# Decay matrices of a hybrid decoder step: the causal mask of the first 128 tokens added in PSUM by TensorE, and the exponential taken from there with a bias

## The chip, the cores and the metric

The kernel runs on one core of a Trainium2 chip. The metric is the device time of one execution in microseconds (us). It was timed in 3 runs, and one further execution was recorded with the profiler; all rows below come from that one.

## The reference

One decoder layer works on 256 prompt tokens and 8 sample tokens of width 2048 (264 columns in all): a SwiGLU feed-forward block, a mixer, a second SwiGLU block, and a final norm, all in float32. The mixer has two halves, an RG-LRU recurrence and a state-space (SSD) group with 16 heads, worked in two chunks of 128 tokens. The change concerns the decay matrix inside a chunk:

```
dA_cs = cumsum(dt * A)                      # per head, over the 128 tokens of a chunk
diff  = dA_cs[l] - dA_cs[s]                 # 128 x 128 per head
Lmat  = exp(where(s <= l, diff, -inf))      # causal
M     = (C B^T) * Lmat
y     = M @ (x*dt) + (state term, second chunk only)
```

## The kernel before

The five engines run hand-ordered programs that meet only at semaphores. Nearly all the time TensorE works through weight pieces: a piece is 4 blocks of 128 rows by 256 columns. For each piece ScalarE writes its rounded high part (`w_hi`, line 664), VectorE the remainder (`w_lo`, line 973), and TensorE does 24 matmuls of 264 columns with them (lines 1603 to 1605). The weights come by DMA from SyncE's queue into `raw`.

Every program walks the same steps. A step `j` of a segment is two pieces on TensorE, while ScalarE and VectorE prepare pieces `2j+3` and `2j+4`; after its pieces, each engine does the small tasks that belong to the step. In the mixer's segments `lru` (16 steps, r = 0 to 15) and `z` (r = 16 to 23) these tasks are:

- the heads in pairs, `item` k = 0 to 7 for the first 128 tokens (r = 4 to 11) and k = 8 to 15 for the second (r = 15 to 22). TensorE's `bcast(k)` (line 1719) writes the cumulative sums of two heads, the same in all partitions, into PSUM bank `b5`; VectorE's `item_decay(k)` (line 1223) subtracts the per-partition sum `cst` and clips at 0, into `dmat` (a view of `xdec`); ScalarE's `item_exp(k)` (line 757) takes the exponential in place; VectorE's `item_m(k)` (line 1234) multiplies by the masked C B product `cbm` (its upper part is zero); one step later TensorE's `y_item(k)` (line 1730) multiplies with the tokens, and VectorE's `item_y(k)` (line 1242) adds that to `xbc`;
- the RG-LRU half: every 4 steps (t = r // 4) ScalarE drains two feature tiles (`conv_first`, lines 737 to 745), VectorE convolves them (`conv_half`, lines 1166 to 1175), TensorE multiplies them with the gate weights (`gates`, lines 1765 and 1766, at r = 4t+2 and 4t+3, each waiting for its `conv_half`), ScalarE takes tanh, exp, tanh and square root (lines 765, 851, 855, 857), and VectorE scans (lines 1344 to 1353);
- the sample tokens' states on GpSimd (lines 621 to 630), four items in every 4 steps, spread by TensorE (line 1750, `col_rows`, at r = 4t and 4t+1) and copied by ScalarE (line 785, `spread_b`, `spread_c`); VectorE sums each item (line 1248).

On TensorE a step's order is: two pieces, `y_item`, `bcast`, then `col_rows` or `gates`. On ScalarE: two `w_hi`, `item_exp`, then the other tasks. On VectorE: two `w_lo`, `item_decay`, `item_y`, `item_m`, then the convolution or scan.

The functions that the change touches, and their callers:

Of the kernel before, what the change touches and what calls it, by code (L numbers as in the profile page):

```python
# [21 lines left out]
F32 = mybir.dt.float32  # L22
F32R = mybir.dt.float32r
ALU = mybir.AluOpType
ACT = mybir.ActivationFunctionType
AX_X = mybir.AxisListType.X

P = 128
# [3 lines left out]
NB = 8  # L32
# [10 lines left out]
KW = W // P  # L43
NHEAD = 16
# [99 lines left out]
def build(nc, ins, outs):  # L144
    with ExitStack() as ctx:
# [37 lines left out]
        def layout(entries):  # L183
# [26 lines left out]

        (xbc, out_l, cin, cfull, cval, xdt, xdec, btok, cbm, s0, s0t, state, spread_b, spread_c,
         gates_w, th, rec, dA, spt, sp2, sp3, sp4, lam2, half_b, exp_a, cst, decl, tot, cdf, dfeat,
         dts_f, dcs_f, xsdt, zs) = layout([
            ("xbc", [P, KX, COLS], F32),
            ("out_l", [P, KW, COLS], F32),
            ("cin", [P, 2, 2, CPAD], F32), ("cfull", [P, 2, COUT], F32),
# [9 lines left out]
            ("cst", [P, 2, NHEAD], F32), ("decl", [P, 2, NHEAD], F32), ("tot", [P, NHEAD], F32),  # L226
            ("cdf", [P, KW], F32), ("dfeat", [P, KW], F32),
            ("dts_f", [P, KW, NB], F32), ("dcs_f", [P, KW, NB], F32), ("xsdt", [P, KW, NB], F32),
            ("zs", [P, KW, NB], F32)])
        prod_even = (ntile[:, 2:4, :].rearrange("p a n -> p (a n)")  # L230
                     .rearrange("p (b n) -> p b n", n=NSTATE))
        prod = [prod_even, part2.rearrange("p a n -> p (a n)")[:, 0:512].rearrange("p (b n) -> p b n", n=NSTATE)]
# [333 lines left out]
        def _(pool):  # L566
# [11 lines left out]
            pool.wait_ge(piece_used, 8 * S_XBC)  # L578
            pool.memset(outcol[:, OUT_ROWS:], 0.0)
            pool.memset(spt[:, :], 0.0)  # L580
            pool.memset(cin[:, :, :, 0:CW - 1], 0.0).then_inc(mix_init, 1)
            pool.memset(gates_w[:, :, :, :], 0.0).then_inc(gates_zero, 1)

# [70 lines left out]
        def _(act):  # L654
# [96 lines left out]

            def item_exp(k):

                act.wait_ge(d_ready, k + 1)
                if k >= 8:
                    A(cexp, b5[:, 0:2 * P].rearrange("p (j n) -> p j n", j=2), ACT.Exp).then_inc(cexp_raw, 1)
                A(dmat[:, k % 2, :, :], dmat[:, k % 2, :, :], ACT.Exp).then_inc(e_ready, 1)
# [207 lines left out]
        def _(dve):  # L965
# [261 lines left out]
            def item_m(k):  # L1227
                c, t = k // 8, k % 8
                g = t // 4
                if k >= 8:  # L1230
                    dve.wait_ge(cexp_raw, k - 7)
                    TT(cexp, cexp, xbc[:, 10 + g, c * P:(c + 1) * P].unsqueeze(1).to_broadcast([P, 2, P]), ALU.mult)
                dve.wait_ge(e_ready, k + 1)
                TT(dmat[:, k % 2, :, :], dmat[:, k % 2, :, :],
                   cbm[:, g, :].unsqueeze(1).to_broadcast([P, 2, P]), ALU.mult).then_inc(m_ready, 1)

# [13 lines left out]
            def dve_tasks(kind, t, j, s, o_, e_):  # L1250
# [3 lines left out]
                if kind == "xbc":  # L1254
# [32 lines left out]
                    if u == 8:  # L1287
                        dve.wait_ge(cs_spread, 1)
                        ch.link(dve.tensor_copy(cst[:, :, :], b7[:, 0:32].rearrange("p (c h) -> p c h", c=2)))
                        TT(decl[:, :, :], b7[:, 32:64].rearrange("p (c h) -> p c h", c=2), cst[:, :, :],  # L1290
                           ALU.subtract).then_inc(decl_sub, 1)
                    if u == 9:
# [13 lines left out]
                if kind in ("lru", "z"):  # L1306
                    r = u + (16 if kind == "z" else 0)
                    if r == 0:
                        dve.wait_ge(xbc_ready, 6)
                        dve.wait_ge(samp_placed, 1)  # L1310
                        TT(xsdt[:, :, :], xbc[:, 0:KW, NT:COLS], dts_f[:, :, :], ALU.mult).then_inc(samp_placed, 1)
                    if r == 1:
                        prep(0)
                    if 4 <= r <= 11:
                        item_decay(r - 4)
                    if 15 <= r <= 22:
                        item_decay(r - 7)
                    if 5 <= r <= 12:
                        item_y(r - 5)
                    if 16 <= r <= 23:  # L1320
                        item_y(r - 8)
                    if 4 <= r <= 11:
                        item_m(r - 4)
                    if 15 <= r <= 22:
                        item_m(r - 7)
                    if r == 13:
                        prep(1)
                    if r == 14:

                        dve.wait_ge(st_made, 3)  # L1330
                        dve.wait_ge(st_placed, 4)
                        ch.link(TT(s0[:, :, :], s0[:, :, :], cdf[:, :].unsqueeze(2).to_broadcast([P, KW, P]), ALU.mult))
                        TT(s0[:, 0:4, :], s0[:, 0:4, :], b5[:, :].rearrange("p (t n) -> p t n", n=P), ALU.add)
                        TT(s0[:, 4:8, :], s0[:, 4:8, :], b6[:, :].rearrange("p (t n) -> p t n", n=P),
                           ALU.add).then_inc(prep_done, 1)
# [184 lines left out]
        def _(pe):  # L1520
# [185 lines left out]
            def bcast(k):  # L1706

                c, t = k // 8, k % 8
                if k == 0:
                    pe.wait_ge(st_placed, 4)  # L1710
                else:
                    pe.wait_ge(d_ready, k)
                if k == 8:
                    pe.wait_ge(prep_done, 3)
                if k > 8:
                    pe.wait_ge(cexp_raw, k - 8)
                for j in range(2):
                    h = 2 * t + j
                    last = MM(b5[:, j * P:(j + 1) * P], dA[:, c, h:h + 1].to_broadcast([P, P]), tri[:, :],
                              start=True, stop=True)  # L1720
                last.then_inc(bc_made, 1)

            def y_item(k):
# [221 lines left out]
```

## Time and profile before

| | |
|---|---|
| median of 3 runs | 2209.46 us (2209.19 to 2210.94) |
| profiled execution, its own time | 2208.22 us |
| its span | 2206.5 us |
| TensorE busy | 2135.2 us, 97% |
| VectorE busy | 1208.8 us, 55% |
| ScalarE busy | 857.1 us, 39% |
| GpSimd busy | 126.9 us, 6% |

Times of rows are from the start of the span. Busy shares are means over stages of different kinds; the items of the first 128 tokens lie between 1081.32 and 1154.41 us, those of the second between 1185.53 and 1246.49 us.

### The profile page before, as it was taken

What the parts mean: (1) busy time and instruction counts of PE and PEld (TensorE: products, weight loads), DVE (VectorE), ACT (ScalarE), POOL (GpSimd) and SP (SyncE); (2) the same over time, 40 slices, a digit from 0 to 9 for tenths busy, and PEclk for the clock granted to TensorE, in tenths of its full rate; (3) what the DMA queues carried; (4) which work ended last, traced back from release to release, by engine and by line L of the source; (5) the groups of instructions that cost most, each with busy time, mean ns of one, the idle gap of its engine ahead of it and who ended that gap; (6) DMA issues with size and microseconds to landing.
All of it is one profiled execution on the core that took longest, in us unless ns stands there. A gap on an engine that the chain in (4) does not pass through costs nothing.

```text
span 2206.5 us, 39959 instructions
## 1 busy us (share of the span) xinstructions
PE 2135.2 (97%) x17397; PEld 1978.6 (90%) x17397; DVE 1208.8 (55%) x1668; ACT 857.1 (39%) x1050; POOL 126.9 (6%) x146
## 2 busy tenths in 40 slices
PE   6999999999999999989998899999999999999998
PEld 4888889888989889979888898999999999999998
DVE  4355575444444445577789867444444444445565
ACT  3433333333333333356555434333333333333332
POOL 0000000000000000011684000000000000000000
PEclk8999999999999999999999999999999999999999
DMA  9988896878888877746554375875577777755453
GB/s 355 327 299 293 283 318 222 321 277 315 305 311 306 311 277 274 242 142 207 158 172 150 119 242 175 289 251 200 172 248 278 276 267 248 261 179 169 157 167 121
DMA packets 394269, 534.17 MB, mean 242 GB/s; under 512 B 13031, under 2 KB 357999, under 8 KB 375407
## 3 DMA queue, kind: packets, MB, share of 16 engines
q1 hardware_dynamic: 371792, 519.28, 68.3%
q10 hardware_dynamic: 22303, 12.33, 1.9%
q8 instruction: 138, 2.26, 0.4%
q14 instruction: 36, 0.29, 0.0%
HBM read 524.37 MB, written 7.19 MB: 241 GB/s over the span
## 4 chain that ended last, share of the span: by engine, by line
PE 89%; DVE 5%; DMA 1%; ACT 1%; issue 1%; POOL 1%; SPq 1%; ACTq 0%; DVEq 0%; POOLq 0%
PE main L1603 23%; PE main L1604 23%; PE main L1605 23%; PE b L1538 5%; PE main L1669 4%; PE main L1671 4%; PE main L1670 4%; DVE w_lo L973 2%; PE b L1548 1%; PE b L1561 1%; DMA first<-in_w_ada 1%; SPq L513 1%; PE b L1525 0%; DMA ada<-in_w_ada 0%; DVE rec L1349 0%
## 5 line engine op out<-in xcount | busy, mean ns | idle before, releaser
L973 DVE TENSOR_TENSOR w_lo<-raw,w_hi 128x1024 fp32r<-128x1024 f32 (+2 forms) x720 | 797.8, 1115 | 900.5 <-ACT w_hi L664 899.1
L664 ACT ACTIVATE w_hi<-raw 128x1024 fp32r<-128x1024 f32 (+2 forms) x720 | 684.9, 956 | 1080.4 <-PE main L1605 920.5
L1603 PE MATMUL main<-h_hi,w_hi 128*128 128x264 f32 x2960 | 854.1, 289 | 18.7 <-DVE h_lo L1068 8.0
L1604 PE MATMUL main<-h_lo,w_hi 128*128 128x264 f32 x2960 | 846.6, 286 | 0.0
L1605 PE MATMUL main<-h_hi,w_lo 128*128 128x264 f32 x2960 | 845.1, 286 | 0.0
L1603 PEld LDWEIGHTS main<-h_hi,w_hi 128*128 128x128 f32 x2960 | 562.6, 190 | 45.9 <-issue 27.5
L1604 PEld LDWEIGHTS main<-h_lo,w_hi 128*128 128x128 f32 x2960 | 561.3, 190 | 0.5
L1605 PEld LDWEIGHTS main<-h_hi,w_lo 128*128 128x128 f32 x2960 | 560.8, 189 | 0.0
L1603 PE MATMUL main<-act_hi,w_hi 128*128 128x264 f32 x1408 | 403.4, 286 | 0.0
L1605 PE MATMUL main<-act_hi,w_lo 128*128 128x264 f32 x1408 | 400.4, 284 | 0.0
L1604 PE MATMUL main<-act_lo,w_hi 128*128 128x264 f32 x1408 | 399.9, 284 | 0.0
L1603 PEld LDWEIGHTS main<-act_hi,w_hi 128*128 128x128 f32 x1408 | 264.7, 188 | 20.1 <-issue 17.6
L1604 PEld LDWEIGHTS main<-act_lo,w_hi 128*128 128x128 f32 x1408 | 265.3, 188 | 0.0
L1605 PEld LDWEIGHTS main<-act_hi,w_lo 128*128 128x128 f32 x1408 | 264.6, 188 | 0.0
L1669 PE MATMUL main<-h_hi,w_hi 128*128 128x264 f32 x704 | 205.6, 292 | 5.1 <-DVE w_lo L973 4.7
L1671 PE MATMUL main<-h_hi,w_lo 128*128 128x264 f32 x704 | 200.6, 285 | 0.0
L1670 PE MATMUL main<-h_lo,w_hi 128*128 128x264 f32 x704 | 200.5, 285 | 0.0
L1669 PEld LDWEIGHTS main<-h_hi,w_hi 128*128 128x128 f32 x704 | 133.5, 190 | 28.9 <-issue 24.0
L1670 PEld LDWEIGHTS main<-h_lo,w_hi 128*128 128x128 f32 x704 | 133.8, 190 | 0.0
L1671 PEld LDWEIGHTS main<-h_hi,w_lo 128*128 128x128 f32 x704 | 133.3, 189 | 0.0
L1538 PE MATMUL b<-ada,cT 128*32 128x512 f32 x1024 | 122.2, 604 | 2.6 <-DVE mods L995 2.5
L1538 PEld LDWEIGHTS b<-ada,cT 128*32 128x32 f32 x1024 | 28.5, 109 | 56.8 <-issue 48.1
(262 smaller groups left out, 993.9 us busy)
## 6 DMA issues: line engine op xcount, KB each, us to landing
raw<-in_w_up SPq DMA_DIRECT2D x132, 1024.0 KB, 5.3
ada<-in_w_ada SPq DMA_DIRECT2D x112, 1024.0 KB, 9.1
raw<-in_w_down SPq DMA_DIRECT2D x96, 768.0 KB, 5.0
raw<-in_w_up SPq DMA_DIRECT2D x88, 512.0 KB, 5.3
raw<-in_w_in SPq DMA_DIRECT2D x36, 1024.0 KB, 5.3
ada<-in_w_ada_f SPq DMA_DIRECT2D x32, 1024.0 KB, 8.8
ada<-in_w_ada SPq DMA_DIRECT2D x56, 512.0 KB, 7.6
raw<-in_w_down SPq DMA_DIRECT2D x32, 512.0 KB, 7.8
```

What stands on the lines that cost most here:

```text
L513: sp.dma_start(quarter_slot(i)[:, v], quarter_columns(0, i, v)).then_inc((ada_landed, first_landed)[i // 4][i % 4], 16)
L664: A(split_view(w_hi, m, kind), raw_piece(m, kind), ACT.Copy).then_inc(hi_done, 1)
L973: TT(split_view(w_lo, m, kind), raw_piece(m, kind), split_view(w_hi, m, kind).bitcast(F32), ALU.subtract).then_inc(lo_done, 1)
L1538: last = MM(b4[32 * j:32 * j + 32, :], cT[:, k, :], ada[:, k % 4, j * 512:(j + 1) * 512], start=k == 0, stop=k == KD - 1, tile_position=(0 ...
L1548: last = MM(b4[32 * j:32 * j + 32, 0:PAIR], cT[:, 2 * i + kk, :], quarter_slot(slot)[:, j // 2, kk, (j % 2) * PAIR:(j % 2 + 1) * PAIR], st ...
L1561: last = MM(b7[32 * j:32 * j + 32, :], cT[:, i, :], ada[:, n % 4, j * 512:(j + 1) * 512], start=i == 0, stop=i == KD - 1, tile_position=(0 ...
L1603: MM(out, wh, hi[:, k, :], start=k == 0, stop=False)
L1604: MM(out, wh, lo[:, k, :], start=False, stop=False)
L1605: last = MM(out, wl, hi[:, k, :], start=False, stop=k == total - 1)
L1669: MM(out, wh, h_hi[:, k, :], start=kk == 0, stop=False)
L1670: MM(out, wh, h_lo[:, k, :], start=False, stop=False)
L1671: last = MM(out, wl, h_hi[:, k, :], start=False, stop=kk == 3)
```

## The change

For the first 128 tokens (k = 0 to 7) `item_decay` is gone. `bcast` adds a second matmul for each head, of the identity with a constant matrix `later` (0 where a token may be seen, -1e30 where it comes later), into the same PSUM region. `item_exp` then reads `b5` directly, in two instructions of 128 columns, each with the head's negated sum `ncs` as bias. The clip at 0 is thereby left out for these items. Semaphores follow: `bcast` waits for `e_ready` where it waited for `d_ready`, and `item_exp` waits for `bc_made`. The items of the second 128 tokens are as they were.

```diff
             pool.memset(outcol[:, OUT_ROWS:], 0.0)
             pool.memset(spt[:, :], 0.0)
+            ch.link(pool.memset(later[:, :], 0.0))
+            ch.link(pool.affine_select(out=later[:, :], in_=later[:, :], compare_op=ALU.is_ge, fill=-1e30,
+                                       base=0, pattern=[[1, P]], channel_multiplier=-1))
...
             def item_exp(k):
 
-                act.wait_ge(d_ready, k + 1)
+                t = k % 8
+                if k < 8:
+                    act.wait_ge(bc_made, k + 1)
+                    if k >= 2:
+                        act.wait_ge(y_made, k - 1)
+                    for j in range(2):
+                        A(dmat[:, k % 2, j, :], b5[:, j * P:(j + 1) * P], ACT.Exp,
+                          bias=ncs[:, 2 * t + j:2 * t + j + 1]).then_inc(e_ready, 1)
+                    return
+                act.wait_ge(d_ready, k - 7)
...
-                dve.wait_ge(e_ready, k + 1)
+                dve.wait_ge(e_ready, 2 * k + 2 if k < 8 else k + 9)
...
+                        TS(ncs[:, :], cst[:, 0, :], -1.0, None, ALU.mult)
...
-                    if 4 <= r <= 11:
-                        item_decay(r - 4)
...
-                    pe.wait_ge(d_ready, k)
+                    pe.wait_ge(*((e_ready, 2 * k) if k <= 8 else (d_ready, k - 8)))
...
                     last = MM(b5[:, j * P:(j + 1) * P], dA[:, c, h:h + 1].to_broadcast([P, P]), tri[:, :],
-                              start=True, stop=True)
+                              start=True, stop=c == 1)
+                    if c == 0:
+                        last = MM(b5[:, j * P:(j + 1) * P], ident[:, :], later[:, :], start=False, stop=True)
```

TensorE, the small tasks of step r = 5 (`y_item(0)`, `bcast(1)`, `col_rows(3)`), before:

```order
L1730 MATMUL b<-xdec,xdt 64x128 [waits m_ready]
L1730 MATMUL b<-xdec,xdt 64x128
L1719 MATMUL b<-tri,dA 128x128 [waits d_ready]
L1719 MATMUL b<-tri,dA 128x128
L1750 MATMUL b<-ident,xbc 128x128 [waits spread_done]
```

The same place now:

```order
L1743 MATMUL b<-xdec,xdt 64x128 [waits m_ready]
L1743 MATMUL b<-xdec,xdt 64x128
L1730 MATMUL b<-tri,dA 128x128 [waits e_ready]
L1733 MATMUL b<-later,ident 128x128
L1730 MATMUL b<-tri,dA 128x128
L1733 MATMUL b<-later,ident 128x128
L1763 MATMUL b<-ident,xbc 128x128 [waits spread_done]
```

Two matmuls stand ahead of `col_rows` (and, at r = 6, 7, 10 and 11, ahead of `gates`), in each of eight steps.

ScalarE in step r = 5, from its second `w_hi` to the next step's first, before:

```order
L664 ACTIVATE w_hi<-raw 128x1024 [waits piece_used,w_landed3]
L774 DMA state<-in_state_ssm 128x4x128 [waits st_out2,st_prod]
L779 DMA out_ssm_sample<-state 128x4x128 [waits st_new]
L757 ACT_TABLE_LOAD
L757 ACTIVATE xdec<-xdec 128x256 [waits d_ready]
L737 ACTIVATE cin<-main 128x2x256 [waits conv_ready,captured,piece_used]
L738 ACTIVATE cin<-main 128x2x8
L745 ACTIVATE cfull<-cin,small 128x288 [waits conv_ready,hist_ready,drained_even]
L745 ACTIVATE cfull<-cin,small 128x288
L785 ACTIVATE spread_c<-b 128x512 [waits st_prod,col_spread]
```

Now:

```order
L667 ACTIVATE w_hi<-raw 128x1024 [waits piece_used,w_landed3]
L786 DMA state<-in_state_ssm 128x4x128 [waits st_out2,st_prod]
L791 DMA out_ssm_sample<-state 128x4x128 [waits st_new]
L763 ACT_TABLE_LOAD
L763 ACTIVATE xdec<-b,ncs 128x128 [waits bc_made]
L763 ACTIVATE xdec<-b,ncs 128x128
L740 ACTIVATE cin<-main 128x2x256 [waits conv_ready,captured,piece_used]
L741 ACTIVATE cin<-main 128x2x8
L748 ACTIVATE cfull<-cin,small 128x288 [waits conv_ready,hist_ready,drained_even]
L748 ACTIVATE cfull<-cin,small 128x288
L797 ACTIVATE spread_c<-b 128x512 [waits st_prod,col_spread]
```

One exponential has become two, and they wait for TensorE's semaphore in place of VectorE's; the table loads and the DMA issues stand where they stood.

VectorE in step r = 5, from `w_lo` to the first half of the convolution, before:

```order
L973 TENSOR_TENSOR w_lo<-raw,w_hi 128x1024 [waits hi_done] x2
L1223 TENSOR_SCALAR xdec<-b,cst 128x128 [waits bc_made]
L1223 TENSOR_SCALAR xdec<-b,cst 128x128
L1242 SCALAR_TENSOR_TENSOR xbc<-xbc,dfeat,b 128x128 [waits y_made]
L1234 TENSOR_TENSOR xdec<-xdec,cbm 128x256 [waits e_ready]
L1166 SCALAR_TENSOR_TENSOR cfull<-cin,small,cfull 128x288 [waits conv0_ready,gate_made,ix_ready]
```

Now:

```order
L985 TENSOR_TENSOR w_lo<-raw,w_hi 128x1024 [waits hi_done] x2
L1254 SCALAR_TENSOR_TENSOR xbc<-xbc,dfeat,b 128x128 [waits y_made]
L1246 TENSOR_TENSOR xdec<-xdec,cbm 128x256 [waits e_ready]
L1178 SCALAR_TENSOR_TENSOR cfull<-cin,small,cfull 128x288 [waits conv0_ready,gate_made,ix_ready]
```

The two subtractions are gone, here and in the seven other steps.

## Rows read from the trace of the kernel before

**Rows 1.** The page: span, busy times, and the chain that ended last

```profile
span 2206.5 us, 39959 instructions
PE 2135.2 (97%) x17397; PEld 1978.6 (90%) x17397; DVE 1208.8 (55%) x1668; ACT 857.1 (39%) x1050; POOL 126.9 (6%) x146
PE 89%; DVE 5%; DMA 1%; ACT 1%; issue 1%; POOL 1%; SPq 1%; ACTq 0%; DVEq 0%; POOLq 0%
```

**Rows 2.** Stretches: from:to, length, busy of PE, PEld, DVE, ACT, POOL, granted clock, DMA

```profile
1096.99:1109.25 12.26, 9.43 (x62) 8.55 (x61) 11.43 (x17) 6.13 (x10) 9.63 (x11) 0.86 0.63 197
1109.25:1116.97 7.72, 7.72 (x62) 7.28 (x61) 4.94 (x8) 4.69 (x9) 7.49 (x8) 1.00 0.52 163
...
1134.18:1146.63 12.45, 9.63 (x61) 8.75 (x60) 11.63 (x16) 6.13 (x10) 10.89 (x12) 0.86 0.64 198
...
1081.32:1154.41 73.09, 66.05 (x494) 61.61 (x492) 63.46 (x87) 41.96 (x62) 52.14 (x46) 0.95 0.56 173
1154.41:1197.05 42.64, 35.16 (x256) 33.06 (x255) 36.73 (x41) 22.12 (x33) 30.59 (x25) 0.92 0.48 144
1197.05:1246.49 49.44, 49.44 (x423) 47.27 (x424) 42.78 (x75) 28.09 (x42) 0.34 (x2) 1.00 0.53 162
```

**Rows 3.** Timeline of TensorE: its idle times in the stretch

```profile
1100.89 1.22 PE L1765 MATMUL b<-cval,gates_w 128*128 128x264 f32 x2 [2.83 <-DVE cval L1175]
...
1131.08 0.39 PE L1603 MATMUL main<-h_hi,w_hi 128*128 128x264 f32 x1 [1.29 <-DVE w_lo L973]
...
1138.08 1.17 PE L1765 MATMUL b<-cval,gates_w 128*128 128x264 f32 x2 [2.82 <-DVE cval L1175]
...
1173.96 2.05 PE L1696 MATMUL b<-btok,xdec 128*128 128x128 f32 x16 [2.13 <-DVE xdec L1215]
```

**Rows 4.** The chain that ended last, from 1094 us on: start, length, what

```profile
1094.97 0.53 DVE xdec L1223 x2
...
1097.31 0.53 DVE cfull L1166
...
1112.55 0.85 ACT th L765 x2
...
1117.48 0.96 ACT w_hi L664
```

**Rows 5.** Waits of all engines, 1081.32 to 1157.95 us: total, times, longest

```profile
ACT xdec L757 <- DVE xdec L1223: 30.8, 8, 6.1
...
DVE w_lo L973 <- ACT w_hi L664: 7.5, 3, 3.9
...
DVE xdec L1234 <- ACT xdec L757: 2.1, 8, 0.5
DVE cfull L1166 <- ACT cfull L745: 1.8, 2, 0.9
```

**Rows 6.** Timeline of TensorE: `bcast(0)` and the work behind it

```profile
1081.32 0.61 PE L1719 MATMUL b<-tri,dA 128*128 128x128 f32 x4
1081.77 1.06 PE L1750 MATMUL b<-ident,xbc 128*128 128x128 f32 x8
```

**Rows 7.** Single lines: durations in ns, min/median/max

```profile
L756 ACT ACTIVATE xdec<-b x8: 384/384/386, 1192.0 to 1241.5; 128x256 f32<-128x256 f32 x8
...
L738 ACT ACTIVATE cin<-main x10: 187/192/200, 975.3 to 1163.6; 128x16 f32<-128x16 f32 x10
...
L1349 DVE TENSOR_TENSOR_SCAN rec<-part,th x8: 659/692/1717, 1089.2 to 1204.7; 128x256 f32<-128x256 f32 x8
```

**Rows 8.** Timeline of ScalarE and VectorE, steps r = 11 and 12

```profile
1151.70 0.42 ACT L757 ACTIVATE xdec<-xdec 128x256 f32<-128x256 f32 x1 [5.29 <-DVE xdec L1223]
1152.03 0.83 ACT L765 ACTIVATE th<-b,half_b 128x264 f32<-128x264 f32 x2
...
1157.95 2.94 DVE L973 TENSOR_TENSOR w_lo<-raw,w_hi 128x1024 fp32r<-128x1024 f32 x2 [3.90 <-ACT w_hi L664]
```

**Rows 9.** Timeline of TensorE: `gates(5)`, at the end of step r = 11

```profile
1148.00 0.61 PE L1766 MATMUL b<-cval,gates_w 128*128 128x264 f32 x2
```

More of the change, by code:

```diff
@@ L212, in build @@
          gates_w, th, rec, dA, spt, sp2, sp3, sp4, lam2, half_b, exp_a, cst, decl, tot, cdf, dfeat,
-         dts_f, dcs_f, xsdt, zs) = layout([
+         dts_f, dcs_f, xsdt, zs, later, ncs) = layout([
             ("xbc", [P, KX, COLS], F32),
@@ L228, in build @@
             ("dts_f", [P, KW, NB], F32), ("dcs_f", [P, KW, NB], F32), ("xsdt", [P, KW, NB], F32),
-            ("zs", [P, KW, NB], F32)])
+            ("zs", [P, KW, NB], F32), ("later", [P, P], F32), ("ncs", [P, NHEAD], F32)])
         prod_even = (ntile[:, 2:4, :].rearrange("p a n -> p (a n)")
```

## Prediction

> **What bounds the kernel now.** I read the page first. TensorE is busy 97% of the span, and 89% of the chain that ended last lies on it [rows 1]: matmuls added anywhere may cost their full length, and work taken from another engine is worth something only where TensorE waits. So the next view is the busy time by stretches. The eight steps with the items of the first 128 tokens, 1081.32 to 1154.41, take 73.09 us, of which TensorE is busy 66.05; the next 42.64 us are looser still (35.16 busy); from 1197.05 on TensorE has no gap at all [rows 2]. The reader is to see that this part of the mixer is the one place near the change where TensorE is late.
>
> A step without a wait takes 7.72 us (r = 7), while r = 6 takes 12.26 and r = 10 takes 12.45 [rows 2]. TensorE's timeline gives the reason: in both, `gates` waits 2.83 and 2.82 us for VectorE's convolution, and there is a wait of 1.29 us for `w_lo` between them [rows 3]. The two long gaps cost more than themselves: the granted clock of their steps is 0.86 as a mean, against 1.00 in a step without gap [rows 2], so part of what follows the gap ran at 1.2 GHz. Of the 4.54 us that r = 6 takes more than r = 7, only 2.83 is the gap. Behind the gap of 1.29 us the first matmul takes 0.39 us, where the two behind each long gap take 1.22 and 1.17 [rows 3]; I count no such loss for it.
>
> Who makes VectorE late? The chain that ended last leaves TensorE in this stretch. It runs over `item_decay`, the convolution, ScalarE's tanh, `w_hi`, then `w_lo` [rows 4]. The waits say the same from the other side: ScalarE's exponential waits 30.8 us in eight times for `item_decay`, up to 6.1 at once; VectorE waits 2.1 us for the eight exponentials, 1.8 us in two times for `cfull`, and 7.5 us in three times for `w_hi` [rows 5]. ScalarE runs in order: while it waits for `item_decay`, the drain of the convolution's input, the copy `spread_c` for GpSimd, the tanh behind `gates` and the next `w_hi` stand behind it.
>
> **The change part by part.** All sums start from the profiled execution (2208.22 us).
>
> TensorE gains 16 matmuls of 128x128 in float32. The four records of `bcast(0)` are two such matmuls, and the next work starts 0.45 us later [rows 6]. So 0.45 us an item, 3.6 us for eight, all exposed where TensorE is not waiting. This is the upper end while the clock is full; at half the clock it would be 7.2. The lower end is 0, if each falls into a wait. I take 3.6.
>
> VectorE loses 16 subtractions. A pair holds its chain for 0.53 us [rows 4], so 4.2 us in eight steps, and the waits for the exponential, 2.1 us, go too: ScalarE can now do it when `bcast` is done, which is while VectorE still works at its two `w_lo`. The wait for `cfull`, 1.8 us, goes as well, since the drain stood behind the exponential. In all 8.1 us of VectorE's path.
>
> ScalarE has two exponentials of 128 columns from PSUM for one of 256. The nearest rows are reads of PSUM with 256 columns, 0.384, and 16 columns, 0.192 us [rows 7]; 128 columns lie between, about 0.28, and with a bias somewhat more: two take 0.4 to 0.8 us, I take 0.6, against 0.42 before [rows 8]. The 0.2 us more are hidden in the 30.8 us that ScalarE waited; without that cover they would cost 1.6 us. The Trainium skill, ScalarE: Activation LUTs, section "What ACT_TABLE_LOAD costs", makes an activation with a bias pointer about 280 ns and 0.833 ns an element, with 93 ns of overlap between neighbours. By that, as an estimate, a pair takes 0.68 us, and the sum stays as it is while the wait covers it; the rows here have no exponential of 128 columns to test it.
>
> The rest costs nothing: the two GpSimd instructions for `later` come at the mixer's start, far ahead of the first item, in an engine that is busy 6% of the span [rows 1]. `ncs` is one small VectorE instruction. The new wait `y_made` of `item_exp` is for a matmul that TensorE has done before the `bcast` that the exponential also needs. The new wait `e_ready` of `bcast(k)` is for an exponential of the step before, over 7 us old if ScalarE isn't late. Only if ScalarE were late by a whole step would `gates`, `col_rows` and the weight matmuls queue behind it.
>
> Now the walk. On TensorE eight steps without waits take 8 x 7.72 = 61.8 us, so 11.3 of the 73.09 are lost now. With the added matmuls it could be at most 11.3 - 3.6 = 7.7 us earlier at 1154.41. The first long gap closes: VectorE is earlier there by two items (1.06), two waits for the exponential (0.5 and 0.2, from the 2.1 in eight) and one for `cfull` (0.9), 2.7 us; TensorE comes 3 x 0.45 = 1.35 later, so 4.0 against a gap of 2.83 [rows 3]. Thereafter TensorE runs ahead by what it lost, and reaches the second one, at r = 10, earlier by what was lost until there, 11.3 less the second gap and its slow clock (2.8 and 1.7), so 6.8, less seven items' matmuls (3.2): 3.6 us. VectorE by then has saved six items' subtractions (3.2), and waits of 1.6 and 1.8, but one pair of `w_lo` that lay beside an idle GpSimd will lie beside a busy one. A scan takes 0.69 us or 1.72 by whether GpSimd works beside it [rows 7], so I take 1.1 off: 5.5. TensorE therefore still waits 2.8 + 3.6 - 5.5 = 0.9 us there, and its lead at the end of the steps is 7.7 - 0.9 = 6.8 us.
>
> What decides the rest is the tail of step r = 11. TensorE's last `gates` matmul starts at 1148.00 and is 0.61 long [rows 9], but ScalarE takes the tanh behind it only at 1152.03, since it is held by the exponential, which waited 5.29 us for `item_decay` [rows 8]. That is 3.4 us of holding, gone when the exponential needs TensorE alone. Tanh, exp, tanh, square root and `w_hi` follow, and VectorE waits 3.90 us for that `w_hi` [rows 8]. So VectorE's restart at 1157.95 moves by 6.8 + 3.4 = 10.2 us. From there to 1197 the path is VectorE's own: TensorE waits for it at 1173.96 [rows 3], is busy 35.16 of 42.64 us [rows 2], and nothing there is changed; the 10.2 us pass through. From 1197.05 on TensorE is without a gap [rows 2] and hands them to the end. Sum: 2208.22 - 10.2 = 2198.0; the median of the runs lies 1.24 us above the profiled time, so 2199.3 against 2209.46. Bounds of the terms: a second gap of 0 gives 11.1 off, one of 2.8 with the slow clock again (1.7) gives 10.2 - 1.9 - 1.7 = 6.6 off.
>
> **The rivals.** Given back to GpSimd (A): GpSimd is busy 52.14 of 73.09 us [rows 2]; `spread_c` will come earlier, and its five vector instructions then lie over other VectorE work. If three more operations of VectorE's path are lengthened by 1.1 us each, the gain is 10.2 - 3.3 = 6.9; if the second gap stays long for it, 6.6, as above. I put this case at 4.4 to 8 us off, about 6.5: time 2203.0. For it: the lengths of one and the same scan. Against: the total of GpSimd's work is unchanged. The Trainium skill, SBUF — State Buffer, says VectorE and GpSimd share a port pair as an exclusive lock, so that one blocks fully. The scan's rows agree; by that rule each meeting costs up to a whole instruction, which is this rival's mechanism.
>
> No net effect (B): VectorE's relief is taken by another wait, GpSimd's sums (line 1248) or `w_hi`, for which it already waits 7.5 us [rows 5], and only the gaps shrink by as much as the matmuls cost. The gain is 0 to 4.4 us, time 2207. Against it: the exponential's hold on ScalarE stands ahead of exactly that `w_hi`.
>
> Slower (C): the added matmuls lie ahead of `gates` in its queue, hence ahead of tanh, square root and `w_hi`. If the gaps are set by something that isn't moved, the 3.6 us are paid: 2213.1; if the steps also fall to the half clock, 7.2: 2216.7. It decides from the point at which the relief is worth less than 3.6 us. The 30.8 us of waits speak against it.
>
> That the change doesn't do what it says I exclude: the order of the programs shows the subtractions gone.
>
> **How the numbers follow.** This kernel's measurement tells about 0.2%, 4.4 us, from no change. Forecast (8 to 13 us faster): 0.55. A (4.4 to 8 faster): 0.27. B (within 4.4 either way): 0.13. C beyond 4.4 slower: 0.05. The likeliest case gives 2199.3. Its own range is 2196.5 to 2201.5. The range for 8 in 10 takes the forecast's case and most of A: 2196.0 to 2205.5. Faster is 0.82, same 0.13, slower 0.05.
>
> **What would show it.** In the new trace: no wait of `gates` near 2.8 us at r = 6, and a granted clock of 1.00 in that step; a wait of 0 to 2 us at r = 10; `bcast` with eight records and 0.9 us to the next work; ScalarE's tanh of r = 11 within 0.2 us of its matmul; VectorE's restart for r = 12 about 10 us earlier, and the same shift at 1197. The prediction is wrong if ScalarE turns out to be held by another semaphore, if `w_lo` in this stretch is longer than the mean of now, or if the 10 us at 1157.95 shrink before 1197.

## The result, and the profile after

The changed kernel takes **2205.50 us** (median of 15 runs, 2204.05 to 2207.67), the kernel before 2210.54 us on the same chip (15 runs, 2209.19 to 2212.14). The ratio is 0.9977, with a 95% interval of 0.9970 to 0.9984: 5.0 us faster, where 10.2 were forecast. The median lies at the very edge of the range given for 8 in 10 (2196.0 to 2205.5) and outside the forecast's own (2196.5 to 2201.5). The kernel before stood at medians from 2208.3 to 2211.0 us on the chips of this study, so ratios are compared below, not absolute times.

The page of the changed kernel, against [rows 1]:

```profile
span 2205.1 us, 40025 instructions
PE 2137.5 (97%) x17429; PEld 1982.2 (90%) x17429; DVE 1207.7 (55%) x1653; ACT 859.9 (39%) x1058; POOL 123.9 (6%) x148
```

The two profiled executions differ by 1.4 us only, less than the medians. The start of the mixer's items came 3.6 us later in the new one (1084.88 for 1081.32), almost all of it behind a transfer of `ada` at 327 us, for which TensorE waited 2.98 us where it had waited 1.43, with a stretch at the half clock behind it. That has nothing to do with the change. So the stretches are compared by their lengths, not their times. Here they are, with the columns of [rows 2]:

```profile
1100.82:1113.09 12.27, 9.84 (x66) 8.96 (x65) 11.99 (x17) 3.48 (x6) 7.29 (x12) 0.86 0.61 188
1113.09:1121.31 8.22, 8.22 (x65) 7.78 (x64) 2.54 (x5) 6.33 (x11) 7.83 (x7) 1.00 0.60 180
1137.64:1147.62 9.98, 8.43 (x66) 7.82 (x65) 9.84 (x11) 3.48 (x6) 9.67 (x12) 1.00 0.52 156
1084.88:1157.29 72.41, 67.17 (x527) 63.57 (x525) 64.05 (x71) 47.69 (x74) 54.20 (x49) 0.98 0.59 178
1157.29:1195.01 37.72, 33.33 (x256) 31.97 (x255) 35.97 (x41) 18.21 (x28) 25.53 (x22) 0.95 0.51 155
1195.01:1244.57 49.56, 49.56 (x421) 47.25 (x420) 42.79 (x75) 28.91 (x43) 0.34 (x2) 1.00 0.52 163
```

The eight steps take 72.41 us for 73.09, and the stretch behind them 37.72 for 42.64. The reader is to see one number above all: VectorE has 16 instructions fewer in the eight steps (71 for 87), and is busy 64.05 us where it was busy 63.46. The subtractions took over 4 us, and its busy time did not fall at all. The idle times of TensorE, to be held against [rows 3]:

```profile
1104.78 1.22 PE L1778 MATMUL b<-cval,gates_w 128*128 128x264 f32 x2 [2.43 <-issue]
...
1140.72 0.68 PE L1778 MATMUL b<-cval,gates_w 128*128 128x264 f32 x2 [1.55 <-issue]
...
1150.40 0.68 PE L1778 MATMUL b<-cval,gates_w 128*128 128x264 f32 x2 [1.26 <-issue]
...
1175.61 0.68 PE L1778 MATMUL b<-cval,gates_w 128*128 128x264 f32 x2 [0.92 <-issue]
```

The wait ahead of `gates` at r = 6 stayed, 2.43 us, with the same half clock behind it (the pair takes 1.22 us and its step has a granted clock of 0.86). The second has shrunk to 1.55, and there is a third at r = 11. The profile names no releaser for these waits ("issue"), but VectorE's timeline shows one: the first three each end 0.1 us behind the end of a convolution, at 1104.68, 1140.63 and 1150.30. Here is that of r = 5:

```profile
1091.95 3.14 DVE L1360 TENSOR_TENSOR_SCAN rec<-part,th 128x256 f32<-128x256 f32 x2
...
1098.17 0.34 DVE L1254 SCALAR_TENSOR_TENSOR xbc<-xbc,dfeat,b 128x128 f32<-128x128 f32 x1
1098.42 1.27 DVE L1246 TENSOR_TENSOR xdec<-xdec,cbm 128x256 f32<-128x256 f32 x1
1099.62 2.50 DVE L1178 SCALAR_TENSOR_TENSOR cfull<-cin,small,cfull 128x288 f32<-128x288 f32 x2
1102.15 1.37 DVE L1185 SCALAR_TENSOR_TENSOR cval<-cin,small,cfull 128x256 f32<-128x256 f32 x1
1103.45 1.23 DVE L1187 SCALAR_TENSOR_TENSOR cval<-cin,small,cfull 128x8 f32<-128x8 f32 x1
```

In the kernel before the same four kinds of instruction took 0.43, 1.14, 1.38 and 1.00 us in that step, 3.95 together (the fence below is of the kernel before). Now they take 6.37 (the fence above). The scans of r = 4, in its first line, are lengthened too: 3.14 us for the pair, 1.27 before.

```profile
1095.97 0.43 DVE L1234 TENSOR_TENSOR xdec<-xdec,cbm 128x256 f32<-128x256 f32 x1 [0.23 <-ACT xdec L757]
1097.31 1.14 DVE L1166 SCALAR_TENSOR_TENSOR cfull<-cin,small,cfull 128x288 f32<-128x288 f32 x2 [0.92 <-ACT cfull L745]
1098.49 1.38 DVE L1173 SCALAR_TENSOR_TENSOR cval<-cin,small,cfull 128x256 f32<-128x256 f32 x1
1099.79 1.00 DVE L1175 SCALAR_TENSOR_TENSOR cval<-cin,small,cfull 128x8 f32<-128x8 f32 x1
```

GpSimd's timeline of the changed kernel stands right beside them. Each of its instructions is as long as one of VectorE's, and they alternate:

```profile
1097.97 1.44 POOL L633 TENSOR_TENSOR ntile<-state,spread_c 128x512 f32<-128x512 f32 x1 [3.43 <-ACT spread_c L797]
1099.36 1.23 POOL L624 TENSOR_TENSOR state<-state,dcs_f 128x512 f32<-128x512 f32 x1
1100.67 1.14 POOL L628 TENSOR_TENSOR part<-spread_b,xsdt 128x512 f32<-128x512 f32 x1
1101.88 1.36 POOL L630 TENSOR_TENSOR state<-state,part 128x512 f32<-128x512 f32 x1
1103.32 1.33 POOL L633 TENSOR_TENSOR part<-state,spread_c 128x512 f32<-128x512 f32 x1
```

An instruction of VectorE on 8 columns takes 1.23 us there; its shortest record in this kernel is 0.22. `item_y` at 1098.17, with one of its tensors in PSUM, keeps its 0.34. The Trainium skill, SBUF — State Buffer, section "Who interferes with whom", makes it an exclusive lock on a shared pair of ports: a VectorE instruction with two inputs in SBUF contends with a GpSimd instruction that reads SBUF, one with at most one input there does not, outside the modes that use both pairs of ports. The trace agrees: `item_m` and the convolution are lengthened, `item_y` is not.

Why did the burst get there? It begins with `spread_c`, which ScalarE copies behind the exponential. The exponential no longer waits for VectorE, and GpSimd's product begins at 1097.97, 13.1 us after the first `bcast`. Before, it began at 1098.31, 17.0 us after it, when `item_m` was through and the convolution half through. The end of that convolution did not move by it: it lay 19.5 us behind the first `bcast` before and lies 19.8 behind it now.

### The profile page after: what moved, and what is told of

Its sections match the earlier page's. It is cut to its first block, busy times and chain, and to the rows that moved or that the text cites. A ratio compares the mean times of both kernels' runs of the same rounds, so it can differ in the third digit from the quotient of the medians.

```text
span 2205.1 us, 40025 instructions
## 1 busy us (share of the span) xinstructions
PE 2137.5 (97%) x17429; PEld 1982.2 (90%) x17429; DVE 1207.7 (55%) x1653; ACT 859.9 (39%) x1058; POOL 123.9 (6%) x148
## 4 chain that ended last, share of the span: by engine, by line
PE 92%; DVE 4%; DMA 2%; issue 1%; SPq 1%; ACT 1%; ACTq 0%; DVEq 0%
PE main L1614 24%; PE main L1615 23%; PE main L1616 23%; PE b L1549 5%; PE main L1680 4%; PE main L1682 4%; PE main L1681 4%; PE b L1559 1%; DVE w_lo L985 1%; DMA ada<-in_w_ada 1%; PE b L1572 1%; DMA first<-in_w_ada 1%; SPq L513 1%; PE b L1730 0%; PE b L1536 0%
```

## The experiments

Each kernel was timed in turn with the kernel before on one chip, which gives its ratio. In the table, "eight steps" is the stretch from the first `bcast` to the eighth `y_item` (at r = 12), VectorE's busy time is that of this stretch, and "region" goes from the first `bcast` to the last `y_item` (r = 23), by the starts in the timelines; all in us. The ratios of e2, e3 and e11 to e13 rest on 4 or 5 executions, the others on 9 to 15.

```
kernel                       ratio   95% interval      eight steps  VectorE  region
before                       -       -                 73.09        63.46    165.10
after                        0.9977  0.9970 to 0.9984  72.41        64.05    159.69
e2 before, light GpSimd      0.9906  0.9892 to 0.9919  61.35        43.99    141.95
e3 after, light GpSimd       0.9918  0.9905 to 0.9932  64.92        39.92    145.51
e4 after, F32R mask          0.9978  0.9969 to 0.9986  72.12        64.50    159.36
e5 before + 16 matmuls       1.0001  0.9992 to 1.0010  73.42        63.44    165.63
e6 after + 16 subtractions   0.9998  0.9989 to 1.0007  76.90        70.56    165.37
e7 after - 16 matmuls        0.9978  0.9969 to 0.9987  72.06        64.56    159.31
e8 after, conv. first        0.9989  0.9980 to 0.9998  74.48        67.18    162.47
e9 before, conv. first       1.0023  1.0013 to 1.0032  78.48        66.74    169.81
e10 after, burst held        0.9978  0.9969 to 0.9987  67.63        58.08    158.81
e11 after, sums later        0.9962  0.9949 to 0.9974  66.58        62.08    155.40
e12 after, both              0.9957  0.9944 to 0.9971  66.89        61.88    155.63
e13 e12, F32R mask           0.9955  0.9942 to 0.9967  65.87        61.93    154.59
e14 before, sums later       0.9985  0.9976 to 0.9994  72.55        62.55    161.59
e15 after + 16 sums          0.9978  0.9969 to 0.9987  72.70        65.48    159.95
e16 after, ScalarE held      1.0019  1.0010 to 1.0028  76.17        58.21    168.31
```

**Without GpSimd's load.** GpSimd's four instructions of a sample item, and VectorE's sum of it, work on 8 of 128 columns; most of the recurrence of the sample tokens is left out.

```
-  pool.tensor_tensor(pr, st, spread_c[:, :, :], ALU.mult)
+  pool.tensor_tensor(pr, st, spread_c[:, :, 0:8], ALU.mult)   # and so for the other three
```

> The kernel before, with GpSimd's four vector instructions for each of the 16 sample items cut from 128 to 8 columns, and VectorE's sums too (most of the sample state's update is left out; all transfers stay). It is the base for the next run. Both theories: faster than before, by 3 to 10 us, since VectorE's instructions are no longer lengthened and its sums no longer wait.

> The changed kernel with the same cut of GpSimd's work and of the sums. Contention theory: without GpSimd the change does what was forecast, so this is more below the light kernel before than 5 us, or it runs at TensorE's own pace of 8.17 us a step, with no wait before gates. Rival (matmuls): the difference between the two light kernels stays at 5 us or falls, with the waits at r = 6 and 10 still near 2 us.

Measured: 2187.39 us for the kernel before and 2189.84 for the changed one, by their ratios 21 and 18 us off, far more than the 3 to 10 expected. The stretches of the two, before and changed:

```profile
1082.85:1144.20 61.35, 61.35 (x494) 58.52 (x492) 43.99 (x87) 45.30 (x66) 19.81 (x46) 1.00 0.67 211
```

```profile
1080.43:1145.35 64.92, 64.92 (x526) 62.09 (x525) 39.92 (x71) 47.68 (x74) 17.95 (x46) 1.00 0.65 200
```

TensorE has no gap in either, and the changed one runs at its own pace of 8.17 us a step. Here VectorE gets its 4.07 us back in full (43.99 to 39.92), they are worth nothing, and the change costs the 3.6 us of its matmuls (61.35 to 64.92; in the medians 2.45). So the change has a value only while GpSimd makes TensorE wait. From these rows VectorE's busy time grows by 19.5 us when GpSimd's load is there in the kernel before (63.46 less 43.99), and by 24.1 in the changed one. Part of both is the shortened sum, the same in the two. The changed kernel's growth is 4.7 us larger, about as much as was taken off.

**The matmuls.** One experiment adds them alone to the kernel before (with a tile of zeros), one makes them cheaper in the changed kernel, one leaves them out of it (there `ncs` holds the sums without the minus, and the decays are left out of the result).

```
+  if c == 0:
+      last = MM(b5[...], ident[:, :], never[:, :], start=False, stop=True)
```

> The kernel before, with the 16 added matmuls alone (they add a tile of zeros, so the values stay). Theory 1, VectorE's chain beside GpSimd decides when TensorE may go on: the waits ahead of the gates products shrink by what the matmuls take (3 x 0.45 us up to r=6, 4 x 0.45 us up to r=10), and the total is 0 to 1.5 us over the kernel before (2209.5 to 2211.5). Rival, TensorE sets every stretch: 8 x 0.45 = 3.6 us over it, about 2213.

```
+  MM(b5[:, 0:2 * P]..., ident_r[:, :], later_r[:, :]..., start=True, stop=False)   # F32R, both heads
-  last = MM(b5[...], ident[:, :], later[:, :], start=False, stop=True)
```

> The changed kernel with the mask added by one matmul of 256 columns in the rounded float32 format for each pair of heads, ahead of the two bcast matmuls, where it is two float32 matmuls of 128 columns now. A matmul of 264 columns in that format takes 0.12 us of TensorE in the weight stream, so the mask costs 0.12 to 0.2 us an item for 0.45. Contention theory: 0.5 to 2 us faster than the changed kernel. Rival (matmuls): 2 to 2.7 us faster.

```
-  last = MM(b5[...], ident[:, :], later[:, :], start=False, stop=True)
+  bias=ncs[...], scale=0.0
```

> The changed kernel without the 16 added matmuls; the exponential has scale 0 and the bias of the sums, so its values are finite and the decays are left out of the result, with the same instructions on ScalarE. Theory 1, VectorE beside GpSimd decides: like the F32R form, the 3.6 us of matmuls come back as waits ahead of the gates products (4 us and more at r=6, with a half clock behind), 0.5 to 2 us under the changed kernel, 2203.5 to 2205. Rival, the matmuls are paid in full: 3.6 us under it, about 2202.

Measured: ratio 1.0001 with them alone, 0.9978 with the cheap form and 0.9978 without them, against 0.9977 for the changed kernel. The added matmuls cost nothing here that the runs can tell (each ratio is known to some 0.001, 2 us). With them alone, a step is 8.17 instead of 7.72 us, but the waits of `gates` give it back:

```profile
1099.60 0.68 PE L1768 MATMUL b<-cval,gates_w 128*128 128x264 f32 x2 [2.10 <-issue]
...
1136.78 0.68 PE L1768 MATMUL b<-cval,gates_w 128*128 128x264 f32 x2 [2.38 <-issue]
```

They were 2.83 and 2.82 [rows 3]; with the gap of 1.29 for `w_lo` gone too, the eight steps are 0.3 us longer, not 3.6. The granted clock of both steps is 0.86, as before. Without the matmuls in the changed kernel these waits are 2.41 and 3.16, both with a lower clock in the step (0.86 and 0.75), and the eight steps are 0.35 us shorter. The rival, matmuls that are paid in full, falls. Theory 1 has it that the time comes back as waits, and it does; but at r = 6, where it had said 4 us and more, nothing grew (2.43 in the changed kernel), and of the 0.5 to 2 us off the total nothing is seen. The cheap form missed its 0.5 to 2 us in the same way.

**The subtractions put back.** Two on a constant tile ahead of each item in the changed kernel:

```
+  if 4 <= r <= 11:
+      for _ in range(2):
+          ch.link(TS(spare[:, :], tri[:, :], cst[:, 0, 0:1], 0.0, ALU.subtract, ALU.min))
```

> The changed kernel with 16 subtractions put back on VectorE, from a constant in SBUF into a spare tile that nothing reads, two ahead of each item; ScalarE keeps its way without a wait on them. Theory 1, the gain is the work taken off VectorE: 4 to 6 us over the changed kernel, at or above the kernel before (2209.5 to 2211.5). Rival, the gain is ScalarE's earlier start (no hold by a wait on VectorE): within 1.5 us of the changed kernel, 2205.5 to 2207.

```profile
1081.28:1158.18 76.90, 68.51 (x527) 64.64 (x525) 70.56 (x86) 48.30 (x75) 55.23 (x49) 0.96 0.56 171
```

Measured: ratio 0.9998, all of the gain is gone. That looked like proof that the gain is the work taken off VectorE (theory 1), but it is not: the records of the added instructions are 1058 ns as a median, up to 1332, where the subtractions from PSUM had taken 332 to 351. From SBUF to SBUF they are stretched beside GpSimd themselves, though they read one tensor only, so this run put back far more than was removed. It shows how dear two such instructions a row are, and leaves the cause of the gain open.

**The same with instructions that GpSimd does not stretch**, and the fourth corner: ScalarE held as before, without the work.

```
+  for n in (2 * r - 8, 2 * r - 7):                      # e15, at the same place, 4 <= r <= 11
+      dve.tensor_reduce(spare[:, 3 * n:3 * n + 3], tri[:, 0:64]..., AX_X, ALU.add)
```

> The subtractions put back in another form, since on constants in SBUF they took 1.06 us each as a median beside GpSimd, where those from PSUM had taken 0.34: now two sums of 192 columns with one input ahead of each item in the changed kernel, a kind of instruction that kept its length beside GpSimd so far (0.68 us for 512 columns), some 0.35 us each. Theory 1, the gain is VectorE's relief: all or nearly all of the 5 us is gone, ratio 0.999 to 1.001, and VectorE is busy 3 to 5 us more in the eight steps. Rival, the gain is ScalarE's earlier start and the former run only showed its own dear instructions: ratio 0.9975 to 0.9985.

```
+  dve.tensor_reduce(spare[:, r - 4:r - 3], tri[:, 0:8], AX_X, ALU.add).then_inc(d_ready, 1)   # e16
...
+  act.wait_ge(d_ready, k + 1)                           # ahead of the exponential
```

> The changed kernel with ScalarE held as in the kernel before and nothing of VectorE's work back: ScalarE's exponential of the first eight items also waits for a sum of 8 columns on VectorE that stands where item_decay stood. With the run before (VectorE's work back, ScalarE free: 0.9978) this makes the fourth corner. Theory 2, the gain is ScalarE's earlier start, of which the tanh's 3.4 us at r = 11 is the main part: it is gone, ratio 0.9988 to 1.0003, and VectorE's restart for r = 12 is back at 75 to 77 us behind the first bcast. Theory 1, VectorE's relief brings it: 0.9972 to 0.9982.

Measured: 0.9978 with the work back (2206.70 us, the kernel before 2211.01 on that chip), and 1.0019 with the hold back (2212.58 for 2209.11). With the run that adds the matmuls to the kernel before, that gives four corners:

```
                     subtractions' time on VectorE    without it
ScalarE held         1.0001 (e5)                      1.0019 (e16)
ScalarE free         0.9978 (e15)                     0.9977 (after)
```

Theory 1 falls. The 16 added sums have the length of the removed subtractions (335 to 352 ns a record), and cost nothing: the ratios differ by 0.0001, known to some 0.001, and VectorE's restart for r = 12 lies 72.9 us behind the first `bcast` for 72.6. The hold alone (e16 against the changed kernel, which differ in that wait and a sum of 8 columns) costs 0.0042, 9 us, more than the whole gain. The two runs of the upper row differ in more than VectorE's time: the one has one exponential for a pair of heads, the other two. In VectorE's timeline of the run with the added sums one sees why they cost nothing, against the fence of the changed kernel above:

```profile
1097.62 0.60 DVE L1331 TENSOR_REDUCE spare<-tri 128x3 f32<-128x192 f32 x2
1098.14 0.34 DVE L1254 SCALAR_TENSOR_TENSOR xbc<-xbc,dfeat,b 128x128 f32<-128x128 f32 x1
1098.39 0.75 DVE L1246 TENSOR_TENSOR xdec<-xdec,cbm 128x256 f32<-128x256 f32 x1
1099.06 2.51 DVE L1178 SCALAR_TENSOR_TENSOR cfull<-cin,small,cfull 128x288 f32<-128x288 f32 x2
1101.61 1.37 DVE L1185 SCALAR_TENSOR_TENSOR cval<-cin,small,cfull 128x256 f32<-128x256 f32 x1
1102.90 1.22 DVE L1187 SCALAR_TENSOR_TENSOR cval<-cin,small,cfull 128x8 f32<-128x8 f32 x1
```

The pair of added sums takes 0.52 us ahead of `item_y`, and `item_m` is shorter by as much, 0.75 for 1.27. GpSimd's burst begins 13.1 us behind the first `bcast` in both, and the convolution ends 19.8 us behind it in both (1104.12 less 1084.32, and 1104.68 less 1084.88). It ends with that burst, whatever VectorE did ahead of it: the five instructions of GpSimd pace the five of VectorE, and the burst starts when ScalarE has copied `spread_c`. VectorE's busy time in the eight steps says the same, 65.48 us for 64.05, with 4 us of work more:

```profile
1084.32:1157.02 72.70, 67.19 (x526) 63.86 (x524) 65.48 (x87) 47.74 (x74) 54.10 (x49) 0.98 0.59 177
```

With ScalarE held, VectorE is busy only 58.21 us, the least but for the held burst and the light runs, and the kernel is the slowest but one. It stands and waits for the exponentials instead, and TensorE for it:

```profile
1079.53:1155.70 76.17, 68.19 (x527) 64.05 (x525) 58.21 (x79) 44.07 (x71) 52.15 (x46) 0.98 0.53 167
```

```profile
DVE xdec L1247 <- ACT xdec L764: 9.3, 8, 2.0
```

VectorE's restart for r = 12 is at 1158.78 there, 79.3 us behind the first `bcast`; in the changed kernel it is 72.6. That is later than expected, too (75 to 77), and 1.0019 is outside the expected range: the waits suggest that a hold costs more when ScalarE has two exponentials behind it and VectorE nothing to do meanwhile, but no run takes that apart.

**Another order on VectorE.** The convolution ahead of `item_y` and `item_m`:

```
+  if kind == "lru" and j in (1, 2):
+      conv_half(6 + t, j - 1)
   if 5 <= r <= 12:
       item_y(r - 5)
...
-  if kind == "lru" and j in (1, 2):
-      conv_half(6 + t, j - 1)
```

> The changed kernel, with VectorE's convolution of a tile placed ahead of item_y and item_m of the same row. Theory 1: the products of the gates wait for the convolution alone, which is no longer behind the 1.6 us of item_y and item_m that GpSimd lengthens; the wait at r=6 falls from 2.4 us to about 0.8 with the clock at 1.00, that at r=10 to 0; 2.5 to 4 us off, 2202 to 2203. Rival, GpSimd's load sets VectorE's pace whatever the order, and the row's end decides: no change, 2205 to 2206.

> The kernel before with the same new order (item_decay, convolution, item_y, item_m). Theory 1: the same kind of gain, the wait of 2.8 us at r=6 falls to about 1.3: 1.5 to 3 us under the kernel before (2207.5 to 2209). Rival, as in the run with the changed kernel: no change.

Measured: 0.9989 for the changed kernel and 1.0023 for the kernel before. Both theories missed: it got worse, clearly in the kernel before, by hardly more than the noise in the changed one (0.9989 for 0.9977). The waits of `gates` at r = 6 and 10 are gone, as foreseen, but TensorE now stops earlier in the same step, at the `y_item` that needs `item_m`. In the changed kernel:

```profile
1099.54 0.44 PE L1743 MATMUL b<-xdec,xdt 128*64 128x128 f32 x4 [2.69 <-DVE xdec L1246]
...
1135.97 0.69 PE L1743 MATMUL b<-xdec,xdt 128*64 128x128 f32 x4 [3.73 <-DVE xdec L1246]
```

`y_item` stands ahead of `gates` in TensorE's queue, so the result that TensorE takes first must come first. Of these two orders the old one is the better.

**The burst moved.** GpSimd's first product with `spread_c` waits for the first convolved tile of the row:

```
+  if q and i == 0:
+      pool.wait_ge(conv_ready, 12 + 2 * q + 1)
   pool.tensor_tensor(pr, st, spread_c[:, :, :], ALU.mult).then_inc(st_prod, 1)
```

> The changed kernel with GpSimd's product with spread_c of items 4, 8 and 12 held until VectorE has written the first convolved tile of the same row. Theory 1, the burst of GpSimd's instructions that begins with spread_c is what lengthens item_m and the convolution at r=5 and r=9: item_m back at 0.4 us, the two tap instructions of the convolution at 1.1 to 1.2 together, the 128x8 one at 0.2, the wait at r=6 under 0.5 us with the clock at 1.00; VectorE then waits 1.3 us for the sum of item 4, and the burst falls on the convolution of the next row, which TensorE's lead of some 2 us takes in part: 1 to 3 us under the changed kernel, 2202.5 to 2204.5. Rival, the lengthening is not GpSimd's or goes with it whatever its place: 2205 to 2207.

VectorE's timeline of the row r = 5, and the stretch of the eight steps:

```profile
1095.79 0.42 DVE L1248 TENSOR_TENSOR xdec<-xdec,cbm 128x256 f32<-128x256 f32 x1
1096.12 1.14 DVE L1180 SCALAR_TENSOR_TENSOR cfull<-cin,small,cfull 128x288 f32<-128x288 f32 x2
1097.30 0.48 DVE L1187 SCALAR_TENSOR_TENSOR cval<-cin,small,cfull 128x256 f32<-128x256 f32 x1
1097.70 0.23 DVE L1189 SCALAR_TENSOR_TENSOR cval<-cin,small,cfull 128x8 f32<-128x8 f32 x1
1097.84 0.70 DVE L1370 TENSOR_TENSOR out_l<-silu_g,rec 128x528 f32<-128x528 f32 x1
1099.71 0.69 DVE L1262 TENSOR_REDUCE samp<-ntile 128x4 f32<-128x512 f32 x1 [1.16 <-POOL ntile L635]
```

```profile
1082.81:1150.44 67.63, 65.44 (x527) 62.24 (x525) 58.08 (x70) 47.69 (x74) 49.80 (x45) 1.00 0.62 191
```

The same instructions take 2.27 us instead of 6.37, the wait at r = 6 is gone, the clock stays at 1.00, and the eight steps are 67.63 us, almost the 66.3 that the forecast had come to (73.09 less its 6.8). With the burst behind the convolution, the convolution no longer ends with it, and the first gap closes: this shows what kept it open. But the run is not faster than the changed kernel (0.9978 for 0.9977, where 1 to 3 us had been expected): VectorE waits 7.2 us in four times for GpSimd's products, GpSimd ends later, and the stretch behind the eight steps takes 41.51 us instead of 37.72. The load was moved, not removed.

**The sums a row later**, alone and with the burst held:

```
-  if kind == "lru" and u or kind == "z" and u == 0:
-      sum_item(u - 1 if kind == "lru" else 15)
+  if kind == "lru" and u >= 2 or kind == "z" and u < 2:
+      sum_item(u - 2 if kind == "lru" else 14 + u)
```

> The changed kernel with VectorE's sum of each sample item taken one row later (GpSimd's order is unchanged, its two product tiles are free one row later). Theory 1: VectorE no longer waits for GpSimd (7.4 us in two waits in the changed kernel), but GpSimd starts each item later or at the same time and lengthens as many instructions: between 2 us less and 1 us more, 2203.5 to 2206.5. Rival, VectorE's waits for GpSimd's products are the limit: 4 us and more off, 2201.5 or less.

> Both of these: GpSimd's burst held behind the first convolved tile, and the sums one row later, so that VectorE does not wait for the held product. Theory 1: the sum of the two gains, no wait at r=6, 2 to 4 us under the changed kernel, 2201.5 to 2203.5. Rival, GpSimd's work lengthens as many instructions wherever it stands: 2205 to 2207.

> The held burst and the later sums together with the mask as one 256-column F32R product instead of two F32 products an item. Where the waits ahead of the gates products are gone in the eight steps, a cheaper product should be saved in full: eight steps at 7.85 instead of 8.17 us, 2.5 us under the run with the held burst and the later sums (2199.4), about 2197. Rival, VectorE beside GpSimd still sets the end of the stretch: the 2.5 us come back as waits at r=10 and behind, 2198.5 to 2200.

> The kernel before with the sums taken one row later, nothing of the change. Theory 1, GpSimd lengthens VectorE's instructions about as much as the subtractions took: the later sums bring 1 to 4 us here too (2204.5 to 2207.5), and the change is worth 4 to 6 us on top of them (2201.0 was measured with both). Theory 2, what the change freed on VectorE was spent in its waits for GpSimd's products, and the later sums set it free: nothing here (2208 to 2210), and the change worth 8 to 10 us on top.

Measured: 0.9962 alone (2201.03 us), 0.9957 with the burst held (2199.37), 0.9955 with the F32R mask too (2200.81, on a chip where the kernel before took 2210.93). All three are clear of the kernel before. Against the changed kernel (0.9970 to 0.9984) the last two are clear, while the interval of the later sums alone (0.9949 to 0.9974) still touches it; it is the simplest. Their intervals do not tell the three from each other. The 3 us that the later sums bring lie between the two expectations (at most 2, or 4 and more). VectorE's rows with the later sums:

```profile
1079.86:1146.44 66.58, 65.24 (x526) 62.25 (x524) 62.08 (x71) 47.67 (x74) 53.01 (x45) 1.00 0.62 192
```

There is one wait of TensorE left in the eight steps, 1.34 us, and VectorE no longer waits for GpSimd in them. It is still busy 62.08 us, but starts its row earlier. In the kernel before the later sums give 0.9985, so on top of them the change is worth 0.9962 / 0.9985 = 0.9977, the same 5 us as without (each ratio is known to some 0.001, 2 us; the 8 to 10 us of theory 2 would be 0.9955 to 0.9964, of which only the near end is within that noise). So VectorE's waits for GpSimd's products look like a second cost, independent of the change, and not like what ate its gain. The F32R mask makes the eight steps 1.0 us shorter where 2.5 were expected, and the ratio no better, as the rival had it.

## Why the prediction was wrong

The direction held, and one of the two mechanisms: ScalarE's release is the gain, and VectorE's relief brought nothing that the runs can tell. The failed term is the largest of the sum.

- **The term that failed: "In all 8.1 us of VectorE's path", with only 1.1 us taken off.** The forecast let this time pass to TensorE as a lead. In the rows where TensorE waits, VectorE's convolution ends with GpSimd's burst, and work taken off ahead of the burst only makes the first stretched instruction longer. The convolution of r = 5 was to end 2.7 us earlier; against the first `bcast` it ended 0.3 us later. Putting 4 us of work back costs nothing (0.9978 for 0.9977). The forecast had seen that the burst comes earlier, and priced it as some lengthened instructions, not as the thing that sets the row's end.
- **"The first long gap closes": wrong,** for this reason: 2.43 us and a clock of 0.86 are still there. The second was forecast at 0.9 us and is 1.55; one of 1.26 at r = 11 was not forecast. The lead at the end of the eight steps is 0.7 us instead of 6.8. With the burst held it is 5.5.
- **The hold of ScalarE's tanh, 3.4 us: right,** and by the timelines most of what the change brings (no run holds this tanh alone). The tanh of r = 11 follows its `gates` matmul, as the second row below (ScalarE's timeline) shows, and waits for nothing else. VectorE's restart for r = 12, the third row, stands 72.63 us behind the first `bcast` instead of 76.63: 4.0 us earlier, about the sum of 0.7 and 3.4.

```profile
1149.18 0.62 ACT L763 ACTIVATE xdec<-b,ncs 128x128 f32<-128x128 f32 x2 [3.26 <-PE b L1733]
1151.57 0.85 ACT L777 ACTIVATE th<-b,half_b 128x264 f32<-128x264 f32 x2 [1.76 <-PE b L1779]
...
1157.51 2.77 DVE L985 TENSOR_TENSOR w_lo<-raw,w_hi 128x1024 fp32r<-128x1024 f32 x2 [0.35 <-ACT w_hi L667]
```

- **"The 10.2 us pass through": they more than passed.** 4.0 us at the restart became 5.6 at the end of this part (115.73 to 110.13 us).
- **The added matmuls:** their length was right, 0.89 us to the next work, eight records. "I take 3.6" was right without GpSimd's load (3.57) and within a few tenths of 0 with it, as three runs show: they lie in waits.
- **ScalarE's two exponentials:** 0.62 us a pair, as the first of these rows shows; 0.6 was forecast.
- **The rivals.** A gave the right size (4.4 to 8 us off) and the right cause, GpSimd's burst beside VectorE, though not in its full form: it too counted VectorE's relief, less three operations at 1.1 us. C's mechanism, matmuls that are paid, is seen only where GpSimd's load is taken away. B's wait for GpSimd's sums exists, but costs the same with and without the change.
- **From the restart to 1197:** the gain grows from 4.0 to 5.6 us, and the traces say where the 1.6 lie. By the `gates` of r = 15 (1187.89 before, 1186.70 now) the gain is 4.75: VectorE's pair of `w_lo` at r = 13 took 4.28 us before and 2.35 now, most of which its later instructions give back. The other 0.85 is TensorE's clock: from there to the first `y_item` of the second chunk it was granted 0.73 before and 0.83 now, for the same matmuls. No run shows that part to be the change's: the run with the added sums had 0.80 there, the one with the matmuls alone 0.69.

## What to carry to other kernels

Where two engines lock each other out, ask first which of the two paces the row that the waiting engine needs. If a burst of the other one does, work taken off ahead of it is worth nothing here; the place of the burst is what moves the row's end. Holding it did so, and only moved the load; putting the consumer of its product a row later brought 3 us, with the change and without. And test a relief by putting back work of the same length in a form that is not itself stretched: the first attempt here misled.

## What the runs showed of the hardware

- A subtraction of 128x128 on VectorE takes 0.34 us from PSUM and 1.06 as a median from SBUF to SBUF beside GpSimd (0.28 at best).
- A VectorE instruction of 128x8 elements with two inputs in SBUF takes 0.22 us alone and up to 1.23 beside GpSimd; one of 128x256 takes 0.42 and 1.27, and one of 128x288 0.52 and 1.25. In that row the size hardly matters, the number of instructions does.
- GpSimd's load, with the sums that follow it on VectorE, is worth about 21 us of 2209 in the kernel before, though GpSimd is busy 6% of the span [rows 1].
- A gap of TensorE doesn't by its length alone decide on the half clock: in the run with ScalarE held, the step with a gap of 2.92 us at r = 6 kept a granted clock of 1.00, and the one with a gap of 2.91 us at r = 10 had 0.87.
- An exponential of 128 columns from PSUM with a bias takes 0.36 us, and a pair 0.62.
